# Expert weights in 2 MB units with 16 KB rows, and x1 kept in DRAM during the experts

## The diff under test

A unit is now 2 MB and an expert has six: four of w_gu, in which each partition gets two adjacent rows of 8 KB (16 KB in one piece), and two of w_down, in which each partition gets two pieces of 8 KB. Eleven places of 2 MB replace 21 of 1 MB. To make room, x_sb lies in the area of the places: x1 is stored to DRAM before the place is filled, and is loaded again behind the last expert unit, into a place that has come free. Contraction indices inside a w_gu unit are now interleaved, which the transposed gather follows by a stride. In the last expert the filler matmuls stand in three groups of 10 instead of six groups of 4.

```diff
-UNIT = GU
-UNITS = 12
-PLACES = 21
-PLACE_AT = (0, 1, 2, 3, 14, 15, 16, 17, 8, 9, 10, 11, 12, 4, 5, 6, 7, 13, 18, 19, 20)
+UNIT = 2 * GU
+UNITS = 6
+GU_UNITS = 4
+PLACES = 11
+PLACE_AT = (0, 1, 7, 8, 4, 5, 2, 3, 6, 9, 10)
...
+        x1_kept = nc.dram_tensor("x1_kept", (SEQ, D), F32).ap()
...
-        x_sb = sb("x_sb", [P, TT, D])
+        x_sb = parena[:, 14 * D:16 * D].rearrange("p (t n) -> p t n", t=TT)
...
+        x1_at = unit_at(E * UNITS, 0)[:, 0:TT * D].rearrange("p (t n) -> p t n", t=TT)
...
-            if u < KC:
-                src = w_gu[ex, u * P:(u + 1) * P, :].rearrange("o p n -> (o p) n")
-                dst = unit_at(start, u)
+            dst = unit_at(start, u)
+            if u < GU_UNITS:
+                src = w_gu[ex, 2 * u * P:2 * (u + 1) * P, :].rearrange("o (p c) n -> (o p) (c n)", c=2)
             else:
-                f = 2 * (u - KC)
-                src = w_down[ex, f * P:(f + 2) * P, :].rearrange("o (p c) n -> (o p) (c n)", c=2)
-                dst = unit_at(start, u)
+                half = u - GU_UNITS
+                src = (w_down[ex, half * BANK:(half + 1) * BANK, :]
+                       .rearrange("o (b p c) n -> (o p) b (c n)", b=2, c=2))
+                dst = dst.rearrange("p (b n) -> p b n", b=2)
             sp.dma_start(dst, src).then_inc(unit_in[u], 16)
...
-            load_unit(sp, 0, 0, 3)
-
...
-            for u in (0, 1, 2, 4, 5):
+            for u in (0, 1, 2):
                 load_unit(sp, 0, 0, u)
...
-            for u in (6, 7):
-                load_unit(sp, 0, 0, u)
-            for u in (*range(6), 7, 8, 6):
-                if 1 <= u <= 3:
-
-                    sp.wait_ge(wo_used, u)
+            load_unit(sp, 0, 0, 3)
+            for u in (0, 1, 2, 4, 3):
+                if u == 0:
+
+                    sp.wait_ge(wo_used, 2)
+                if u == 1:
+                    sp.wait_ge(attn_out_ps, 2 * TT)
+                if u == 2:
+                    sp.wait_ge(x1_ready, 2 * TT)
+                    sp.dma_start(x1_kept.rearrange("(t p) n -> p t n", p=P), x_sb).then_inc(x1_out, 16)
+
+                    sp.wait_ge(logits_ps, TT)
                 if u == 4:
...
                     sp.wait_ge(h2_ready, TT)
-                if u == 8:
-
                     sp.wait_ge(pos_ps, 1)
-                if u == 6:
+                if u == 3:
+                    sp.wait_ge(x1a_ready, 2 * TT)
+                    sp.wait_ge(squares, TA + 4 * TT)
+                    sp.wait_ge(x1_out, 16)
...
+            at = E * UNITS - PLACES
+            last = sp.value_load(first_block[0:1, bass.ds(at // UNITS + 1, 1)], min_val=1, max_val=BLOCKS)
+            wait_unit_used(sp, at % UNITS, last)
+            sp.dma_start(x1_at, x1_kept.rearrange("(t p) n -> p t n", p=P)).then_inc(x1_back, 16)
...
-                    mm = pe.transpose(xgT_at[:, c * P:(c + 1) * P], xg_sb[:, c * P:(c + 1) * P], ident[:])
+                    mm = pe.transpose(xgT_at[:, c * P:(c + 1) * P], xg_sb[:, c:PW:PC], ident[:])
...
                     for k in range(KC):
-                        pe.wait_ge(unit_in[k], 16 * e + 16)
+                        if k % 2 == 0:
+                            pe.wait_ge(unit_in[k // 2], 16 * e + 16)
...
-                        mm.then_inc(units_used if k < KC - 1 else gu_ps, 1)
-                        if last and 1 <= k < KC - 1:
+                        if k % 2 == 1:
+                            mm.then_inc(units_used if k < KC - 1 else gu_ps, 1)
+                        if last and k % 2 == 1 and k < KC - 1:
...
-                            for i in range(4):
+                            for i in range(10):
                                 pe.matmul(psum[:, YB, PW:PW + P], ident[:], ident[:], start=True, stop=True)
...
-                        if f % 2 == 0:
-                            pe.wait_ge(unit_in[KC + f // 2], 16 * e + 16)
+                        down = GU_UNITS + f // 4
+                        if f % 4 == 0:
+                            pe.wait_ge(unit_in[down], 16 * e + 16)
...
-                                         in1=x_sb[:, t, cols], op0=ALU.mult, op1=ALU.add).then_inc(fin_ready, 1)
+                                         in1=x1_at[:, t, cols], op0=ALU.mult, op1=ALU.add).then_inc(fin_ready, 1)
 
             dve.wait_ge(comb_ps, 1)
+            dve.wait_ge(x1_back, 16)
```

More of the change, by code:

```diff
@@ L49 @@
 GU = 2 * D
-UNIT = GU
-UNITS = 12
-PLACES = 21
-CYCLE = PLACES // math.gcd(PLACES, UNITS)
-PLACE_AT = (0, 1, 2, 3, 14, 15, 16, 17, 8, 9, 10, 11, 12, 4, 5, 6, 7, 13, 18, 19, 20)
+UNIT = 2 * GU
[3 more added lines that the diff above has]
+PLACE_AT = (0, 1, 7, 8, 4, 5, 2, 3, 6, 9, 10)
 UC = D // P
@@ L81, in build @@
                  ("hT_lo_r", 4 * D), ("between_r", 4 * D), ("k_hi_r", 4 * D)))
-        warena = sb("warena", [P, 2 * 6 * UNIT])
-        dn0 = KC * UNIT
+        warena = sb("warena", [P, 24 * D])
+        dn0 = 16 * D
         ada_pair = [[warena[:, (KC * h + 2 * i) * BANK:(KC * h + 2 * i + 2) * BANK] for i in range(KC // 2)]
@@ L96, in build @@
         wo_sb = warena[:, KC * D:2 * KC * D].rearrange("p (k n) -> p k n", k=KC)
-        parena = sb("parena", [P, 14 * D])
+        parena = sb("parena", [P, 16 * D])
         hT = parena[:, 0:4 * D].rearrange("p (k n) -> p k n", k=KC)
@@ L147, in build @@
         g2_row = sb("g2_row", [P, D])
-        work = sb("work", [P, 3 * D + 2 * UNIT])
+        work = sb("work", [P, 7 * D])
         g1_row, sh2_row, a2_row = (work[:, i * D:(i + 1) * D] for i in range(3))
@@ L233, in build @@
         bada_in, bdown_in = sem("bada_in"), sem("bdown_in")
+        x1_out, x1_back = sem("x1_out"), sem("x1_back")
         const_ready = sem("const_ready")
@@ L301, in unit_at @@
             n = PLACE_AT[(start + u) % PLACES]
-            for arena, places in ((warena, UNITS), (parena, 7), (work[:, 3 * D:], 2)):
+            for arena, places in ((warena, 6), (parena, 4), (work[:, 3 * D:], 1)):
                 if n < places:
@@ L305, in unit_at @@
                 n -= places
+        x1_at = unit_at(E * UNITS, 0)[:, 0:TT * D].rearrange("p (t n) -> p t n", t=TT)
         def load_unit(sp, e, start, u):
             ex = bass.ds(e, 1)
-            if u < KC:
-                src = w_gu[ex, u * P:(u + 1) * P, :].rearrange("o p n -> (o p) n")
-                dst = unit_at(start, u)
-            else:
-                f = 2 * (u - KC)
-                src = w_down[ex, f * P:(f + 2) * P, :].rearrange("o (p c) n -> (o p) (c n)", c=2)
-                dst = unit_at(start, u)
+            dst = unit_at(start, u)
+            if u < GU_UNITS:
+                src = w_gu[ex, 2 * u * P:2 * (u + 1) * P, :].rearrange("o (p c) n -> (o p) (c n)", c=2)
+            else:
+                half = u - GU_UNITS
+                src = (w_down[ex, half * BANK:(half + 1) * BANK, :]
+                       .rearrange("o (b p c) n -> (o p) b (c n)", b=2, c=2))
+                dst = dst.rearrange("p (b n) -> p b n", b=2)
             sp.dma_start(dst, src).then_inc(unit_in[u], 16)
         def wait_unit_used(sp, u, blocks):
-            if u == KC - 1:
+            if u == GU_UNITS - 1:
                 sp.wait_ge(gu_ps, blocks)
@@ L325, in wait_unit_used @@
             else:
-                sp.wait_ge(units_used, COUNTED * blocks + (u + 1 if u < KC else u))
+                sp.wait_ge(units_used, COUNTED * blocks + (u + 1 if u < GU_UNITS else u))
         @block.sync
@@ L334, in _ @@
             sp.dma_start(ng0, norm_cols).then_inc(consts_in, 16)
-            sp.dma_start(x_sb[:], x[0].rearrange("(t p) n -> p t n", p=P)).then_inc(x_in, 16)
+            sp.dma_start(x_sb, x[0].rearrange("(t p) n -> p t n", p=P)).then_inc(x_in, 16)
             wq = w_qkv[0].rearrange("(k p) n -> p k n", p=P)
@@ L357, in _ @@
                 sp.dma_start(bias[GRID_W * a:GRID_W * (a + 1)], rpb[:, :, row:row + BROWS, :]).then_inc(bias_in, 16)
-            load_unit(sp, 0, 0, 3)
             sp.wait_ge(proj_ps, 24)
             sp.dma_start(wo_sb, w_o[0].rearrange("(k p) n -> p k n", p=P)).then_inc(wo_in, 16)
-            for u in range(KC, UNITS):
+            for u in (4, 5):
                 load_unit(sp, 0, 0, u)
@@ L860, in expert @@
                     for k in range(KC):
-                        pe.wait_ge(unit_in[k], 16 * e + 16)
+                        if k % 2 == 0:
+                            pe.wait_ge(unit_in[k // 2], 16 * e + 16)
                         for q in range(PARTS):
                             mm = pe.matmul(gate_up[part_rows(q)], xgT[:, k % PC, k // PC, :],
-                                           gate_and_up(unit[k], q), start=False, stop=(k == KC - 1))
-                        mm.then_inc(units_used if k < KC - 1 else gu_ps, 1)
-                        if last and 1 <= k < KC - 1:
+                                           gate_and_up(unit[k // 2][:, k % 2 * GU:(k % 2 + 1) * GU], q),
+                                           start=False, stop=(k == KC - 1))
+                        if k % 2 == 1:
```

(15 more changed lines are left out.)

## The computation

```python
D_MODEL = 1024; SEQ = 256; CTX_LEN = 256; N_EXPERTS = 32; TOP_K = 4; D_EXPERT = D_MODEL

def clamped_swiglu_expert(xb, w_gu, b_gu, w_down, b_down):
    gu = xb @ w_gu + b_gu                      # w_gu: 1024 x 2048
    gate = jnp.minimum(gu[..., :D_EXPERT], SWIGLU_LIMIT)
    up = jnp.clip(gu[..., D_EXPERT:], -SWIGLU_LIMIT, SWIGLU_LIMIT)
    glu = gate * jax.nn.sigmoid(gate * SWIGLU_ALPHA)
    return ((up + 1) * glu) @ w_down + b_down  # w_down: 1024 x 1024

# reference(), latent stream only
h = modulate(rms_norm(x, norm_g[i, 0]), sh1, sc1)
y = neighbourhood_attention(q, k, v, kc, vc, rpb[j]) @ w_o[j]
x = x + g1 * rms_norm(y, norm_g[i, 1])         # this is x1
x = x + g2 * rms_norm(moe(modulate(rms_norm(x, norm_g[i, 2]), sh2, sc2), *moe_w), norm_g[i, 3])
```

## Where the time went without the edit

| | value |
|---|---|
| time, median of 3 runs | 1207.25 us (1205.81 to 1207.6) |
| the profiled execution's own time | 1206.13 us |
| its span in the trace | 1204.4 us |
| TensorE (PE) busy | 1015.6 us, 84% |
| VectorE, ScalarE, GpSimd busy | 275.0, 252.0, 67.7 us |
| DMA, mean over the span | 377 GB/s, 454.62 MB |
| chain that ended last | DMA 49%, PE 40% |

### One profiled run, no edit

The page is one execution under the profiler, slowest core; times in us unless marked ns, Lnnn a source line. Parts: engine busy times, 40 slices in busy tenths (PEclk is TensorE's granted clock), DMA queues, the critical chain, the costliest instruction groups (busy, mean ns, idle before and its releaser), DMA issues.

```text
span 1204.4 us, 23682 instructions
## 1 busy us (share of the span) xinstructions
PE 1015.6 (84%) x9426; PEld 442.6 (37%) x9426; DVE 275.0 (23%) x703; ACT 252.0 (21%) x495; POOL 67.7 (6%) x96
## 2 busy tenths in 40 slices
PE   7999998989867799999868776878998689776775
PEld 5887754544311244434213211322332124211122
DVE  1588564351100012111101100111111011100002
ACT  2532264322211122222111211111221112111112
POOL 0122046210000000000000000000000000000000
PEclk9999999989987799999877978898999789877788
DMA  9996884699999946999999999999999999999995
GB/s 357 397 357 219 191 306 180 244 371 420 421 420 421 421 183 284 420 421 421 420 421 421 421 421 421 421 421 421 421 421 420 421 421 408 420 421 421 421 421 239
DMA packets 74159, 454.62 MB, mean 377 GB/s; under 512 B 9028, under 2 KB 11076, under 8 KB 24840
## 3 DMA queue, kind: packets, MB, share of 16 engines
q1 hardware_dynamic: 68920, 435.11, 88.7%
q0 software_dynamic: 5168, 18.48, 4.3%
HBM read 452.51 MB, written 1.05 MB: 377 GB/s over the span
## 4 chain that ended last, share of the span: by engine, by line
DMA 49%; PE 40%; DVE 4%; SPq 3%; issue 1%; ACT 1%; DVEq 0%; POOL 0%; ACTq 0%
DMA warena<-in_w_gu 20%; PE psum L863 14%; PE psum L904 8%; DMA warena<-in_w_down 7%; DMA parena<-in_w_gu 5%; DMA parena<-in_w_down 5%; DMA work<-in_w_gu 4%; DMA work<-in_w_down 4%; PE psum L669 3%; SPq L317 3%; PE psum L812 2%; PE psum L798 2%; PE psum L555 2%; DMA h<-in_w_ada 2%; PE psum L641 1%
## 5 line engine op out<-in xcount | busy, mean ns | idle before, releaser
L863 PE MATMUL psum<-warena,work 128*32 128x512 f32 x1776 | 253.6, 687 | 73.5 <-DMA warena<-in_w_gu 73.5
L863 PE MATMUL psum<-parena,work 128*32 128x512 f32 x984 | 140.9, 681 | 37.3 <-DMA parena<-in_w_gu 37.3
L1441 DVE TENSOR_SCALAR work<-psum 128x256 f32<-128x256 f32 x47 | 20.0, 425 | 655.6 <-PE psum L863 655.6
L863 PEld LDWEIGHTS psum<-warena,work 128*32 128x32 f32 x1776 | 52.2, 115 | 241.8 <-DMA warena<-in_w_gu 147.3
L904 PE MATMUL psum<-warena,work 128*32 128x256 f32 x1600 | 104.3, 390 | 25.3 <-DMA warena<-in_w_down 18.5
L1120 ACT ACTIVATE work<-work 128x256 f32<-128x256 f32 x47 | 19.6, 416 | 496.6 <-DVE work L1441 496.6
L863 PEld LDWEIGHTS psum<-parena,work 128*32 128x32 f32 x984 | 29.0, 115 | 132.2 <-DMA parena<-in_w_gu 75.4
L904 PE MATMUL psum<-parena,work 128*32 128x256 f32 x1008 | 64.6, 387 | 12.7 <-DMA parena<-in_w_down 8.7
L904 PEld LDWEIGHTS psum<-warena,work 128*32 128x32 f32 x1600 | 45.1, 111 | 69.4 <-DMA warena<-in_w_down 26.8
L812 PE MATMUL psum<-work 32*128 32x256 f32 x768 | 65.1, 461 | 0.6 <-ACT work L1130 0.6
L1120 ACT ACT_TABLE_LOAD x47 | 60.3, 1283 | 1.4 <-issue 0.5
(11 more groups left out here) (220 smaller groups left out, 1078.7 us busy)
## 6 DMA issues: line engine op xcount, KB each, us to landing
warena<-in_w_gu SPq DMA_DIRECT2D x144, 1024.0 KB, 26.7
parena<-in_w_gu SPq DMA_DIRECT2D x89, 1024.0 KB, 26.6
warena<-in_w_down SPq DMA_DIRECT2D x76, 1024.0 KB, 26.0
parena<-in_w_down SPq DMA_DIRECT2D x39, 1024.0 KB, 26.9
work<-in_w_gu SPq DMA_DIRECT2D x23, 1024.0 KB, 26.9
work<-in_w_down SPq DMA_DIRECT2D x13, 1024.0 KB, 26.4
warena<-in_w_ada_first SPq DMA_DIRECT2D x16, 512.0 KB, 15.1
warena<-in_w_qkv SPq DMA_DIRECT2D x4, 2048.0 KB, 27.3
```

Of the source, the lines that this page charges most:

```text
L863: mm = pe.matmul(gate_up[part_rows(q)], xgT[:, k % PC, k // PC, :], gate_and_up(unit[k], q), start=False, stop=(k == KC - 1))
L1441: dve.tensor_scalar(gate_sb, psum[:, GATE_UP, 0:PW], LIMIT, None, ALU.min).then_inc(swiglu, 1)
```

## Expected

Transfer of expert weights was taken as the bound for some 890 us. Terms of -9, -0.7 and +5.1 us summed to about -4.5 us, giving 1203 us, 1196 to 1211 in 8 cases of 10.

## On the chip

About level: a run takes 0.28% less time than it did.

| | before | after |
|---|---|---|
| time, median of 16 runs each | 1206.82 us (1204.78 to 1208.52) | 1203.36 us (1201.06 to 1206.17) |
| ratio, 95% interval | | 0.9972 (0.9965 to 0.998) |
| profiled execution, its own time and span | 1206.13, 1204.4 us | 1201.06, 1199.3 us |
| DMA, mean over the span | 377 GB/s, 454.62 MB | 381 GB/s, 456.68 MB |

The change makes the kernel faster by 3.5 us, 0.28%. In a second comparison, beside an experiment, the ratio was 0.9967 (0.9954 to 0.9979). The profiled execution after was the fastest of its kernel, so the difference of the spans, 5.1 us, is a little larger than that of the medians.

The account below looks back on a forecast made before the run.

Parts of the forecast that it names:

- x1's way through DRAM: Store of x1 just before transfers become the limit, 1 MB, 2.5 us; reload behind the last unit, up to 1 us.
- the start of the expert loads: Coarser places start the second expert's loads in larger, later steps, 1 us lost.
- 1% of 890 us: While transfers set the pace, an expert's 12 MB takes 29.6 instead of 29.9 us, about 9 us less.
- two prices: For expert weight transfers: 5 ns per row and about 20 ns per transfer and engine, both reduced by the change.
- The coarser places: Larger places: 1 us lost at the second expert's loads, 0.7 gained around 435 to 461 us, 1.1 lost after the last landing.
- 0.7 us won around the long stretch of TensorE: Around 435 to 461 us: 2.5 us less, but first place free and last unit used 0.9 us later each.
- 1.1 us at the end: TensorE has 16 more matmuls after the last landing, 1.1 us lost.
- the 22nd megabyte: When all places are full, around 435 to 461 us, one more megabyte is already in, 2.5 us less.
- The strongest rival: 421 GB/s is a ceiling of chip or memory; longer rows bring nothing, 1211 us; chance of slower overall 0.20.

## Afterwards

### Why the prediction was right, and which of its steps were not

**The outcome.** 1203 us was forecast, 1203.4 us measured. The main cause of the gain is the length of the pieces of w_gu: 16 KB in one packet instead of 8 KB. With everything else of the change kept and only w_gu back in pieces of 8 KB, the kernel took 1211.5 us and moved weights at 421 GB/s, as before the change; with the pieces of 16 KB it takes 1203.4 us at 425 GB/s. So the longer pieces give 8.2 us, and the rest of the change takes back 4.7 us (1211.5 against 1206.8 us). That the forecast met the time so closely is in part luck: x1's way through DRAM was charged too much, and the start of the expert loads too little, by nearly the same amount.

**What bounds the kernel.** The prediction took the landing of weights as the pace of some 890 us. That held: the DMA engines are busy at 1.01 of their share in both kernels, and TensorE, which needs 243 us of 300 before and 231 after, waits for units. 1% of 890 us is 8.9 us, and 8.2 and, in a second comparison, 9.2 us were measured.

**Where the rate comes from.** The prediction fitted two prices to the rates of three kinds of rows, 5 ns for each row and about 20 ns for each transfer and engine, and let both shrink. This step was wrong in its split and right in its sum. Half as many transfers at pieces of 8 KB left the rate at 421 GB/s, so a price of a transfer is not seen. A unit of 2 MB takes 4.96 us in pieces of 8 KB and 4.90 us in pieces of 16 KB; per engine these are 16 and 8 pieces, so 8 pieces fewer save 60 ns, about 8 ns each. The fit's lone support for a price of transfers was a stretch early in the kernel with rows of 4 KB in transfers of 512 KB, 414 GB/s against 417 for such rows in one large transfer. In the eight traces that early stretch reads 411 to 416 GB/s, so a difference of 3 was too small to carry a price. Pieces of 8 KB ran at 421 GB/s in each of three arrangements: a 1 MB block in order, two such blocks in one transfer, and rows 16 KB apart in DRAM that end in the same places as in the changed kernel. So it is the length of the piece, not the order in which DRAM is read.

The Trainium skill, page "DMA: Bandwidth & Descriptors", section "Why small descriptors are slow (HBM only)", names a fixed overhead of about 3 cycles for each packet on trn2. With the 850 MHz that the Trainium skill gives in the section "Where 436 GB/s comes from" of the same page, that would be about 3.5 ns (an estimate from that page). The traces agree in that fewer packets for the same bytes take less time, but they put what a packet saved is worth at about 8 ns where 8 KB become 16 KB. The ceiling of 435 GB/s that the same section of the Trainium skill names was not reached: the highest mean over 300 us is 425.

**The store and the reload of x1.** The prediction charged the store the full 2.5 us of its megabyte, and the reload up to 1 us (its sum takes half of that). That step failed: it charged the whole transfer although, as it said itself, the store comes just before transfers become the limit. Put alone into the kernel before, store and reload together changed nothing: 1206.95 against 1206.84 us, ratio 0.9997 (0.9984 to 1.0011). The engines rested there: from 240 to 244 us the kernel before moves 25 GB/s, and with the store 315. In the changed kernel they rest less. With the store left out of it, it took 1201.9 us, 1.5 us less, with overlapping intervals. The windows view of the 80 us from the issue of the router's weights, a fixed point near the end of attention, shows both: the kernel before, the same with the store, the changed kernel without the store, the changed kernel.

```profile
195.86:275.86 80.00, 74.33 (x514) 39.66 (x518) 28.30 (x79) 21.12 (x50) 27.34 (x18) 0.96 0.83 324
196.99:276.99 80.00, 73.20 (x540) 39.04 (x541) 29.76 (x83) 21.44 (x51) 27.30 (x18) 1.00 0.86 336
196.84:276.84 80.00, 74.41 (x538) 39.95 (x538) 29.67 (x83) 21.45 (x51) 27.30 (x18) 0.98 0.82 326
194.87:274.87 80.00, 73.47 (x522) 39.13 (x522) 28.75 (x80) 21.52 (x51) 27.33 (x18) 0.98 0.84 333
```

In the kernel before, the store adds 12 GB/s over 80 us, which is 1.0 MB: all of it goes into time that was free. In the changed kernel it adds 7, about 0.6 of its 1.05 MB; the rest pushes the weights back. By an estimate from these rows that is 1.2 us, and the unit ahead of the long stretch does land 1.2 us later for it, counted from the same issue. The reload is hidden: issued at 1158.14 us, it lands 31.2 us later at 1189.3, and VectorE begins with the final sums at 1190.6, behind ScalarE and TensorE.

**The coarser places.** Forecast at 1 us for the start, 0.7 us won around the long stretch of TensorE, 1.1 us at the end: 1.4 us together. The start was too small. The traces of the kernel before and of the changed one with w_gu in pieces of 8 KB, both at 421 GB/s, can be laid beside each other. Two things differ at the start. First, the kernel before fetches one 1 MB unit of the first expert during attention, ahead of the attention's output weights; with 2 MB units there is no such early load, and that megabyte comes later. The issue of that unit, and the windows view from 124 us, before, and then with 2 MB units:

```profile
124.84 5.02 SPq L317 DMA_DIRECT2D warena<-in_w_gu  x1
...
124.00:150.00 26.00, 25.49 (x105) 18.41 (x105) 12.35 (x19) 5.30 (x9) 1.19 (x2) 1.00 0.85 186
```

```profile
124.00:150.00 26.00, 26.00 (x110) 19.09 (x109) 12.93 (x19) 5.91 (x11) 1.36 (x2) 1.00 0.71 150
```

Second, the second expert's first load waits for a whole 2 MB place of the attention's output weights. The windows view from 213 us, in the same order:

```profile
213.00:224.00 11.00, 11.00 (x39) 5.94 (x38) 4.14 (x10) 2.79 (x10) 1.74 (x1) 1.00 0.58 236
224.00:232.00 8.00, 8.00 (x25) 3.90 (x25) 0.92 (x3) 0.59 (x1) 3.47 (x2) 1.00 0.72 262
```

```profile
213.00:224.00 11.00, 11.00 (x39) 5.79 (x38) 4.24 (x11) 2.67 (x8) 1.44 (x1) 1.00 0.46 189
224.00:232.00 8.00, 8.00 (x26) 4.04 (x25) 0.69 (x1) 0.59 (x1) 3.47 (x2) 1.00 0.47 168
```

In the last column are 186 against 150 GB/s, which is 0.9 MB less in 26 us, and then 236 and 262 against 189 and 168, which is 1.3 MB less in 19 us. What is not made up before transfers set the pace is lost. The unit ahead of the long stretch, in the kernel with 2 MB units,

```profile
388.99 29.59 DMA parena<-in_w_down
```

lands at 418.6 us instead of 414.9. Counted from the issue of the router's weights (195.57 and 195.86 us) that is 4.0 us later. Of these the store has some 1.2, so the start has 2.8, where 1 was forecast. How it divides between the two causes no run shows.

Then transfers rest while TensorE works on one expert in several blocks, with all places full. The windows view around their return, in the same order:

```profile
455.00:480.00 25.00, 24.76 (x304) 9.93 (x296) 3.74 (x13) 5.34 (x9) 0.00 (x0) 1.00 0.76 313
```

```profile
455.00:480.00 25.00, 24.51 (x312) 10.77 (x308) 5.50 (x18) 6.62 (x12) 0.00 (x0) 1.00 0.54 214
```

At 421 GB/s once they run, transfers come back 18.6 and 12.7 us before 480 us, so at 461.4 and 467.3 us: another 2.2 us of delay, where the prediction had 1.8 (the last unit used and the first place free 0.9 us later each). From there to the last landing (1192.8 and 1196.0 us) the coarse kernel needs 2.7 us less, 728.7 against 731.4: that is the 22nd megabyte, already in place, as the prediction had it (2.5 us). So 0.5 us are won here, where 0.7 were forecast.

Behind the last landing there are 32 matmuls instead of 16. The chain of waits, in the same order:

```profile
1192.80 1.11 PE psum L904 x16
```

```profile
1196.08 3.36 PE psum L919 x32
```

These 3.36 us are no measure of 16 more matmuls. In the changed kernel itself the same 32 took 1.98 us, 0.9 more than the 16, and that answers to the 1.1 forecast. The other 1.4 us are TensorE's clock in that one execution:

```profile
1196.00:1199.50 3.50, 3.31 (x32) 1.38 (x32) 0.00 (x0) 0.04 (x1) 0.00 (x0) 0.58 0.13 53
```

TensorE had stood for 2.5 us before these matmuls, and the mean granted clock is 0.58, for most of the time the lower of its two levels. The profiled execution of the changed kernel stood as long and kept 1.00. The clock fell here in four of the six traces with 2 MB places and in one of the two with 1 MB; whether it falls more often with the coarser units these few traces do not settle.

Together, at the full clock, 4.0 + 2.2 - 2.7 + 0.9 = 4.4 us, close to the 4.7 of the medians. About 1.2 of them are the store and 3.2 the coarser places. The prediction had 3.0 for x1 and 1.4 for the places, 4.4 us too: two terms, each off by nearly 2 us, that cancel.

**The strongest rival** was that longer pieces bring nothing and the extra cost stays, 1211 us. This is what the kernel shows when w_gu travels in pieces of 8 KB: 1211.5 us. The condition, a ceiling at 421 GB/s, did not hold.

**What stays open.** Why doubling pieces from 8 to 16 KB gives 1.2% for w_gu units (4.96 to 4.90 us) when rows of 4 KB inside one 4 MB transfer already ran at 417 to 420 GB/s in short stretches is not settled; pieces of 4 KB were not tried on the experts' weights. A longer piece is also a longer stay of an engine on one partition; no run tells the two apart. What the store costs in the changed kernel, 1.2 us by one trace and 1.5 by the medians, is inside the intervals. No run puts back the early load of the first expert alone, so its share of the 2.8 us at the start is not known.

### What to carry to other kernels

Where a kernel waits for DMA engines that are always busy, give each partition the longest contiguous piece that the layout allows and let a stride in a later operation undo the interleaving: here 8 to 16 KB made the w_gu units 1.2% faster, while fewer transfers of the same pieces gave nothing. Count what larger units cost at the points where loads wait for places, above all where the stream starts: also which early loads no longer find a place. Look how much time the DMA engines have free from the moment when an extra transfer is issued until they set the pace; the same 1 MB store cost nothing in the kernel before and, by its traces, some 1.2 us in the changed one. Lay two traces beside each other from a common event, as the same kernel's attention part ended 0.5 us apart in two traces, and in all eight up to 2.1. A fit through rates of different stretches gives a sum; which of its terms is real takes a run that changes one of them.

### What the runs showed of the hardware that was not expected

A piece of 16 KB moves in one packet, and the small packet for each transfer and engine has no price that the rate shows: with 967 or 1,924 of them in 300 us the rate was 421 GB/s both times. A packet saved was worth about 8 ns of an engine. The same two rows of a partition, fetched as two pieces of 8 KB into the same place, cost 9.2 us over the kernel.

After standing for 2.5 us, TensorE ran the last 32 matmuls of the experts in 1.98 us at a granted clock of 1.00 in one execution of the changed kernel, and after 2.8 us in 3.03 us at a mean of 0.62 in another.
